# A two-block network on one core: attention stages by pairs of row halves, forget sums by way of DRAM, fewer norm sums on TensorE

## The chip, the core and the metric

The kernel runs on one core of one Trainium2 chip, as one launch. The metric is the device time of that launch in microseconds (us). Everything is float32: there is one sequence of 256 tokens with 1,024 channels (272 tokens in the second block, which puts 16 meta tokens in front).

## The reference, cut to what matters

```python
# block 1: modulation, gated delta rule and banded attention side by side, then a layer norm,
# a gated FFN with a 3-tap convolution, and a second layer norm
h = x * (1.0 + scale_t) + shift_t
proj = h @ w_in                                  # 1024 x 9232
o_a = gated_deltanet(qkv_a, z_a, beta_raw, a_raw, ...)   # 8 heads, chunks of 64
#   decay[i, j] = exp(g[i] - g[j]) for j <= i, g = cumsum of the log gates in a chunk
o_b = chunk_band_attention(q_b, k_b, v_b, rel_bias)      # 16 heads of 64
mix = (gate_a * (o_a @ w_branch_a) + gate_b * (o_b @ w_branch_b)) @ w_o
x = layernorm(ALPHA * x + gate_t * mix, ln1_g, ln1_b)
ffn = conv_ffn(x * (1.0 + scale_f) + shift_f)
x = layernorm(ALPHA * x + gate_f * ffn, ln2_g, ln2_b)
# block 2: two layers
for i in range(2):
    xn = rms_norm(h, attn_norm[i])
    gq, gk, gv, gr, glr, fq, fk, fv, ff = split(xn @ w_in[i])
    o_gla = gla_chunk_causal(gq, gk, gv, log_a)          # 4 heads, key width 64, 5 chunks
    log_f = log_sigmoid(ff + b_forget[i])
    c = cumsum(log_f)                                    # one sum per head and token
    logits = fq @ fk.T / 8 + c[query] - c[key], masked   # 8 heads of width 64
    o_fox = softmax(logits) @ fv
    o_gla, o_fox = rms norms per head, o_gla * silu(gr)
    h = h + concat(o_gla, o_fox) @ w_out[i]
    h = h + conv_ffn(rms_norm(h, ffn_norm[i]))
return rms_norm(h, final_norm)[:, 16:]
```

## The kernel before, in words

**Tiles.** Activations lie with channels on the partitions: a [1024 x 256] activation is eight tiles of 128 x 256 (128 x 272 in block 2), numbered k = 0 to 7. A weight matrix is cut into *units* of 128 output channels; there are 367. For each unit SyncE's queue loads up to 512 KB into one of six buffers `raw_weights`, ScalarE rounds them into `weights_hi` (`split_hi`, L1812), VectorE subtracts to get the rest, `weights_lo` (`split_lo`, L2222). The activations are split the same way. A unit is then up to eight steps of three TensorE matmuls (hi by hi, hi by lo, lo by hi; helper `mm`, L1443) into one PSUM bank of its own, out of eight. An *evacuation* takes the bank out. All other matmuls are plain f32 and come from the same line, transposes from L1446.

**Order.** A Python function `plan()` lays out the order of all stages on all engines before the program is built. It keeps eight banks and a time for each stage kind (`LASTS`), and each engine then runs its list in order, waiting on semaphores. `put`/`do` append a stage, `need` waits for others, `grab`/`give` take and free a bank, `room()` says how many banks units may hold. An engine never skips ahead in its list.

**Raw units.** At a norm, the factor that depends on the sum over all channels is not known until every tile is there. A few of the first units after a norm therefore run on tiles that are not yet normalized (`raw_tile`: `xr_hi` on ScalarE, `xr_lo` on VectorE) and their results are scaled afterwards in the bank (`ln_rescale`, `meta_rescale`, `rescale` on VectorE). `RAW_UNITS` says how many: three at most norms, six at the second layer norm (units 165 to 170).

**Norms.** Sums over channels are TensorE matmuls with a matrix of ones: `x_sum` per tile. A layer norm is `x_sum` over the eight tiles, then `ln_center`, `ln_square`, `ln_sum` (eight matmuls), `ln_rsqrt` and `ln_scale`, each on two tiles at a time, then per tile `hf_scale`, `x_hi` and `x_lo` after the first norm (`ln1`), or `ln_out` and a further root-mean-square norm after the second (`ln2`, site `rms`). At the sites that sum squares, GpSimd adds up the first `PRE` = 6 squares (`pre_sum`, L2763), so that three matmuls are left.

**Attention of block 2.** Heads are 64 wide. `spread` (L2118) puts each head of a pair alone into a 128-row tile whose other half is zero (`fox_zero`); row 64 or 0 of that half carries ones in the queries and the negated forget sums in the keys, so that one 128-row matmul gives q·k minus c of the key. `fox_c` (two DMAs) brings the sums into those rows. `fox_scores` (PE, per head, three pieces) then `fox_max` (DVE: adds c of the query and the mask, takes the maximum), `fox_exp`, `fox_recip`, `fox_scale` (GpSimd, L2811), `fox_turn`, `fox_keep`, `fox_out`. The gated linear attention is `gla_u` per chunk, `gla_state`, `gla_o` per head.

**Delta stage of block 1.** For a group of two heads `dg_gb` broadcasts the gate sums to all partitions: two matmuls of 256 columns into one bank, and four of 128 columns into a second one, `dg_gc`, for `dg_decays`.

## Time and profile before

| What | Value |
|---|---|
| three timed runs | 1365.16 to 1366.92 us, median 1366.9 |
| the profiled execution | 1366.58 us, span 1364.8 us |
| TensorE (PE) busy | 1312.9 us, 96% of the span |
| VectorE (DVE), ScalarE (ACT), GpSimd (POOL) busy | 68%, 57%, 37% |
| mean granted TensorE clock | 0.985 of full speed |
| loaded from HBM | 219.06 MB, 161 GB/s over the span |

PE counts as busy while any matmul is under way; matmuls overlap in the array, so a matmul's listed length is its latency, and its cost is the distance between starts. A row of the timeline has the start in us from the span's start, the length, engine, line, operation, output <- inputs, and for PE the size of the array used and the shape of the moving tensor; "xN" says how many records a row merges (an f32 matmul has two records), and "[t <- engine tile line]" how long the engine stood idle before it and who ended that.

### The profile page before, as it was taken

Reading aid. Unit: us, or ns where it says so; the run is one execution under the profiler, and the core shown is the slowest. Engines: PE = TensorE matmul, PEld = TensorE weight load, DVE = VectorE, ACT = ScalarE, POOL = GpSimd, SP = SyncE. Lnnn points to the kernel's source line nnn. Section 1 sums busy time; section 2 is a strip of 40 time slices with the busy share of each in tenths; the row PEclk is TensorE's granted clock in tenths of the full one; section 3 lists DMA queues with packets and bytes.
Section 4 is the critical chain, followed back from the end, with each engine's and each line's share of the span. In section 5 each row is a group of like instructions: output and inputs, shape, how many; then the busy total and the mean of one; then the engine's idle time right before and its main releaser. Section 6 shows DMA issues by size and latency. Waiting matters only on the chain.

```text
span 1364.8 us, 27661 instructions
## 1 busy us (share of the span) xinstructions
PE 1312.9 (96%) x11272; PEld 1255.5 (92%) x11272; DVE 924.4 (68%) x1536; ACT 782.1 (57%) x1460; POOL 502.0 (37%) x521
## 2 busy tenths in 40 slices
PE   6898999999999799999899999999999999999997
PEld 6898888888999799999887989999999898999997
DVE  6886685866466797767784458667578445876765
ACT  2554655644564565645667567546468656764643
POOL 0699999892032241302125031304042403140403
PEclk9899999999999999999989999999999999999999
DMA  9766544452555256665413345555554243566551
GB/s 384 260 225 225 188 160 133 152 159 79 170 185 175 89 171 212 187 180 155 148 51 105 125 137 164 178 172 181 153 177 146 85 132 102 178 191 187 182 164 58
DMA packets 63502, 221.92 MB, mean 163 GB/s; under 512 B 7904, under 2 KB 10000, under 8 KB 62352
## 3 DMA queue, kind: packets, MB, share of 16 engines
q1 hardware_dynamic: 63376, 220.15, 50.6%
q8 instruction: 90, 1.47, 0.4%
q14 instruction: 36, 0.29, 0.1%
HBM read 219.06 MB, written 1.05 MB: 161 GB/s over the span
## 4 chain that ended last, share of the span: by engine, by line
PE 84%; POOL 7%; DVE 5%; ACT 1%; DMA 1%; SPq 1%; issue 1%; DVEq 0%; POOLq 0%; ACTq 0%
PE bank L1443 81%; POOL w_ada_late L2774 3%; PE bank L1446 2%; POOL arena L2776 2%; DVE weights_lo L2222 2%; DVE arena L2230 1%; SPq L1391 1%; POOL arena L2811 1%; DMA arena<-in_w_early 1%; DMA w_ada_late<-in_w_late 0%; ACT arena L1806 0%; DVE residual L2230 0%; POOL arena L2772 0%; DVE residual L2222 0%; DVE small L2686 0%
## 5 line engine op out<-in xcount | busy, mean ns | idle before, releaser
L2222 DVE TENSOR_TENSOR weights_lo<-raw_weights,weights_hi 128x1024 fp32r<-128x1024 f32 (+1 forms) x367 | 456.8, 1248 | 233.6 <-ACT weights_hi L1812 233.2
L1812 ACT CAST weights_hi<-raw_weights 128x1024 fp32r<-128x1024 f32 (+1 forms) x367 | 378.5, 1033 | 373.4 <-PE bank L1443 363.9
L1443 PE MATMUL bank<-hin_hi,weights_hi 128*128 128x256 f32 (+2 forms) x1576 | 469.0, 298 | 9.7 <-POOL hin_lo L2741 4.4
L1443 PE MATMUL bank<-hin_hi,weights_lo 128*128 128x256 f32 (+2 forms) x1576 | 452.6, 287 | 0.0
L1443 PE MATMUL bank<-hin_lo,weights_hi 128*128 128x256 f32 (+2 forms) x1576 | 451.5, 286 | 0.0
L1443 PE MATMUL bank<-u_hi,weights_hi 128*128 128x256 f32 (+3 forms) x1312 | 379.6, 289 | 9.5 <-POOL u_lo L2741 6.4
L1443 PE MATMUL bank<-u_lo,weights_hi 128*128 128x256 f32 (+3 forms) x1312 | 373.2, 284 | 0.0
L1443 PE MATMUL bank<-u_hi,weights_lo 128*128 128x256 f32 (+3 forms) x1312 | 373.1, 284 | 0.0
L1443 PEld LDWEIGHTS bank<-hin_hi,weights_hi 128*128 128x128 f32 x1576 | 302.8, 192 | 20.1 <-issue 10.7
L1443 PEld LDWEIGHTS bank<-hin_lo,weights_hi 128*128 128x128 f32 x1576 | 302.9, 192 | 1.2 <-issue 0.5
L1443 PEld LDWEIGHTS bank<-hin_hi,weights_lo 128*128 128x128 f32 x1576 | 302.6, 192 | 0.0
L1443 PEld LDWEIGHTS bank<-u_hi,weights_hi 128*128 128x128 f32 x1312 | 248.3, 189 | 13.4 <-POOL u_lo L2741 6.6
L1443 PEld LDWEIGHTS bank<-u_lo,weights_hi 128*128 128x128 f32 x1312 | 248.0, 189 | 1.0
L1443 PEld LDWEIGHTS bank<-u_hi,weights_lo 128*128 128x128 f32 x1312 | 247.9, 189 | 0.0
L2230 DVE SCALAR_TENSOR_TENSOR arena<-bank,parameters,arena 128x255 f32<-128x255 f32 (+4 forms) x360 | 173.4, 484 | 43.0 <-ACT arena L1806 36.6
L2791 POOL TENSOR_TENSOR arena<-arena 128x256 f32<-128x256 f32 (+2 forms) x66 | 54.3, 823 | 335.6 <-DVE arena L2230 335.6
L2741 POOL TENSOR_TENSOR hin_lo<-arena,hin_hi 128x256 fp32r<-128x256 f32 (+2 forms) x86 | 84.0, 983 | 160.1 <-ACT hin_hi L2022 58.3
L2774 POOL TENSOR_SCALAR w_ada_late<-w_ada_late,parameters 128x256 f32<-128x256 f32 x112 | 139.8, 1249 | 4.8 <-DMA w_ada_late<-in_w_late 4.8
L1443 PE MATMUL bank<-arena 64*64 64x64 f32 (+11 forms) x1904 | 126.9, 251 | 0.6 <-ACT arena L1995 0.3
L1443 PEld LDWEIGHTS bank<-arena 64*64 64x64 f32 (+4 forms) x1904 | 100.7, 144 | 22.2 <-issue 8.8
L2776 POOL TENSOR_TENSOR arena<-arena,w_ada_late 128x256 f32<-128x256 f32 x112 | 96.0, 857 | 9.3
L1806 ACT ACTIVATE arena<-bank,parameters 128x256 f32<-128x256 f32 (+2 forms) x172 | 92.6, 542 | 3.0 <-DVE bank L2226 1.7
(148 smaller groups left out, 1077.7 us busy)
## 6 DMA issues: line engine op xcount, KB each, us to landing
raw_weights<-in_weights SPq DMA_DIRECT2D x343, 512.0 KB, 3.7
w_ada_late<-in_w_late SPq DMA_DIRECT2D x32, 512.0 KB, 3.8
raw_weights<-in_weights SPq DMA_DIRECT2D x24, 384.0 KB, 3.0
arena<-in_w_early SPq DMA_DIRECT2D x8, 1024.0 KB, 11.6
arena<-in_bias SPq DMA_DIRECT2D x8, 256.0 KB, 3.6
residual<-in_x SPq DMA_DIRECT2D x1, 1024.0 KB, 13.9
out_x<-residual SPq DMA_DIRECT2D x8, 128.0 KB, 2.0
constants<-in_consts SPq DMA_DIRECT2D x1, 952.0 KB, 15.5
```

Source lines behind the costliest of these rows:

```text
L1391: e.dma_start(walpha[0:GLA_LOW, :].rearrange("p (l n) -> p l n", l=LAYERS), ins["w_alpha_up_2"].rearrange("l p n -> p l n")).then_inc(S["o ...
L1443: return e.matmul(dst, left, right, start=start, stop=stop, skip_group_check=skip)
L1446: return e.transpose(dst, src, C("ident", rows, rows=rows))
L1806: return e.activation(dst, src, f, **kw)
L1812: e.copy(unit_hi(i), unit_raw(i)).then_inc(S["split_hi"], 1)
L2222: return e.tensor_tensor(dst, a, b, op)
L2230: return e.scalar_tensor_tensor(out=dst, in0=a, scalar=s, in1=b, op0=op0, op1=op1)
L2741: return e.tensor_tensor(dst, a, b, ALU.subtract)
L2774: e.tensor_scalar(w, w, cact[:, k:k + 1], None, ALU.mult).then_inc(S["late_sum"], 1)
L2776: e.tensor_tensor(total, total, w, ALU.add).then_inc(S["late_sum"], 1)
L2791: e.tensor_tensor(y, y, sg[:, n, 0:T], ALU.mult).then_inc(S["ffn_mul"], 1)
L2811: e.tensor_scalar(x, x, rsum[0:w, c + p:c + p + 1], None, ALU.mult).then_inc(S["fox_scaled"], 1)
```

## The change

1. **Scores by pairs.** `spread` copies both heads of a pair at once, `fox_scores` runs per pair: for each of three pieces one matmul on rows 0 to 63 and one on rows 64 to 127, into two banks. `fox_zero` is gone. `gla_u` (two chunks at a time) and `gla_o` (two heads) go the same way.
2. **Forget sums by way of DRAM.** SyncE writes the 8 x 272 sums to DRAM, waits for that, and reads them back to all 128 partitions (1.1 MB). GpSimd adds the mask to them, per head in three pieces (`fox_base`), where `fox_max` then adds the scores.
3. **Fewer norm sums.** `PRE` is now given for each site. At `ln1` and `("down", 0)` six tiles are added on GpSimd and three matmuls are left of eight; at both `out` sites and `("down", 1)` all eight are added, and one matmul is left of three. `ln_sum` takes squares 6 and 7 and the sum of the others, which GpSimd adds two tiles wide (`ln_add`): four matmuls of eight.
4. **Layer norms.** Raw tiles 4 to 7 wait for the last `ln_square`. After `ln1` the raw units' rescaling waits for the last `hf_scale`; at the other norms the last raw units' rescaling waits for `norm_x` 3 (at the second layer norm the last four, at norms with three raw units the last one).
5. **Seven raw units** at the second layer norm, and `room()` up to seven banks.
6. **`dg_gb`** loses the four matmuls of 128 columns; `dg_decays` reads the first bank by row halves, in six operations where there were four.

```diff
-RAW_UNITS = {"hf": 3, ("attn", 0): 6, ("attn", 1): 3, ("ffn", 0): 3, ("ffn", 1): 3}
+RAW_UNITS = {"hf": 3, ("attn", 0): 7, ("attn", 1): 3, ("ffn", 0): 3, ("ffn", 1): 3}
-PRE = 6
+PRE = {"ln1": 6, "rms": 6, ("down", 0): 6, ("down", 1): 8, ("down", 2): 6, ("out", 0): 8, ("out", 1): 8}
...
-        return min(3 + len(self.parked), 6)
+        return min(3 + len(self.parked), 7)
...
             o.parked.add(i)
+            if v == "hf":
+                yield from need(("hf_scale", KD - 1))
...
             if v != "hf":
                 yield from need(("rms_rsqrt", v))
+                raw = [j for j, un in enumerate(o.units) if un["raw"] == v]
+                if i not in raw[:len(raw) - 4]:
+                    yield from need(("norm_x", v, 3))
...
     def raw_ready(v, k):
         yield from need(("fold", v, 6))
+        if k >= 4:
+            yield from need(("ln_square", "ln1" if v == "hf" else "ln2", 3))
...
+    def forget_spread(l):
+        yield o.now + 2.2
+        put("fox_spread", l)
+        o.lands(("fox_c_there", l), 5.0)
...
+    def fox_base(l, h):
+        yield from need(("fox_c_there", l))
+        if h >= NFOX:
+            yield from need(("fox_out", l, (h - NFOX) // 2))
+        yield from do("fox_base", l, h)
...
             def fox_c(l):
                 sp.wait_ge("forget_v", 6 * l + 4)
...
-                for r, row in enumerate(EXTRA):
-                    e.dma_start(by_parity(fkx)[row:row + 1, r, :, :], thin[4 * r:4 * r + 4, 4, :]).then_inc(S["fox_c"], 16)
+                e.dma_start(forget_out[:, :], thin[0:8, 4, :]).then_inc(S["fox_c"], 16)
+
+            def fox_spread(l):
+                sp.wait_ge("fox_c", 32 * l + 16)
+                e.dma_start(fsum, forget_out.rearrange("h t -> (h t)").rearrange("(o n) -> o n", o=1).broadcast_to([P, FOX_HEADS * LEN2])).then_inc(S["fox_c"], 16)
...
-                for hh in range(2):
-                    for r in range(2):
-                        t = mm(c[half(r), hh * P:(hh + 1) * P], C("ident", 1, rows=8, at=2 * g + hh).broadcast_to([8, CH]), rows[:, r])
...
             def ln_sum(v, a):
...
-                for k in (2 * a, 2 * a + 1):
-                    t = mm(b[:, 0:SEQ], C("ones"), sq[:, k, 0:SEQ], k == 0, k == KD - 1)
+                for k in ((6, 7), (0, 1))[a]:
+                    t = mm(b[:, 0:SEQ], C("ones"), sq[:, k, 0:SEQ], k == 6, k == 1)
...
+            def gla_o(l, i):
+                b = [enter("gla_o", l, 2 * i + r) for r in range(2)]
...
-                    t = mm(b[:, a:a + n], hist[o0:o0 + 64, 2 * c + i, :], gq[o0:o0 + 64, i, a:a + n])
+                    for r in range(2):
+                        t = mm(b[r][:, a:a + n], hist[half(r), 2 * c + i, :], gq[half(r), i, a:a + n])
...
-                pe.wait_ge("fox_c", 16 * 2 * (l + 1))
                 for at_, (a, w), n, tile, mask_at in PIECES:
-                    t = mm(b[0:w, at_:at_ + n], fqx[:, h, a:a + w], fkx[:, h, 0:n])
+                    for r in range(2):
+                        t = mm(b[r][0:w, at_:at_ + n], fq[half(r), j, a:a + w], fk[half(r), j, 0:n])
...
-                    stt(L[0:w, at_:at_ + n], b[0:w, at_:at_ + n], cq, C("fox_mask", n, rows=w, at=mask_at), ALU.add, ALU.add).then_inc(S["fox_max"], 1)
+                    stt(L[0:w, at_:at_ + n], b[0:w, at_:at_ + n], cq, L[0:w, at_:at_ + n], ALU.add, ALU.add).then_inc(S["fox_max"], 1)
...
+            def ln_add(v, a):
+                total = sq[:, 0:2, 0:SEQ]
...
+                e.tensor_tensor(total, total, sq[:, 2 * a:2 * a + 2, 0:SEQ], ALU.add).then_inc(S["ln_add"], 1)
...
+            def fox_base(l, h):
+                L = fl[:, h % NFOX, :]
+                pool.wait_ge("fox_c", 32 * (l + 1))
...
+                    e.tensor_tensor(L[0:w, at_:at_ + n], fsum[0:w, FORGET_ROW[h], 0:n], C("fox_mask", n, rows=w, at=mask_at), ALU.add).then_inc(S["fox_base"], 1)
```

**DVE after the first layer norm, before.** `bank<-bank,w_ada_late` is `ln_rescale` of a raw unit, `bank<-bank` its `rescale`, `residual<-residual,w_ada_late` is `ln_scale`, `arena<-residual,w_ada_late` is `hf_scale`, `u_lo` the last step to a normalized tile.

```order
L2222 TENSOR_TENSOR bank<-bank,w_ada_late 128x256
L2222 TENSOR_TENSOR residual<-residual,w_ada_late 128x2x256
L2227 TENSOR_SCALAR arena<-residual,w_ada_late 128x256 x2
L2222 TENSOR_TENSOR bank<-bank,w_ada_late 128x256
L2222 TENSOR_TENSOR weights_lo<-raw_weights,weights_hi 128x1024
L2222 TENSOR_TENSOR u_lo<-arena,u_hi 128x256
L2230 SCALAR_TENSOR_TENSOR arena<-bank,parameters,arena 128x255
L2230 SCALAR_TENSOR_TENSOR arena<-bank,parameters,arena 128x254
L2226 TENSOR_SCALAR bank<-bank 128x256
```

The same engine and place in the changed kernel, up to the last tile:

```order
L2253 TENSOR_SCALAR arena<-residual,w_ada_late 128x256
L2248 TENSOR_TENSOR weights_lo<-raw_weights,weights_hi 128x1024
L2253 TENSOR_SCALAR arena<-residual,w_ada_late 128x256 x2
L2248 TENSOR_TENSOR u_lo<-arena,u_hi 128x256
L2248 TENSOR_TENSOR bank<-bank,w_ada_late 128x256 x3
L2248 TENSOR_TENSOR u_lo<-arena,u_hi 128x256
L2252 TENSOR_SCALAR bank<-bank 128x256 x3
L2256 SCALAR_TENSOR_TENSOR arena<-bank,parameters,arena 128x255
```

The three raw units' rescaling and their convolution taps (128x255, 128x254) have moved from between the tiles to behind the last `hf_scale`.

**DVE after the second layer norm, before.** `bank<-bank,arena` 128x16 and 128x256 are the two parts of one raw unit's rescaling, `arena<-residual,parameters,arena` is `norm_x`.

```order
L2222 TENSOR_TENSOR bank<-bank,arena 128x16
L2230 SCALAR_TENSOR_TENSOR bank<-bank,arena 128x256
L2222 TENSOR_TENSOR bank<-bank,arena 128x16
L2230 SCALAR_TENSOR_TENSOR bank<-bank,arena 128x256
L2230 SCALAR_TENSOR_TENSOR arena<-residual,parameters,arena 128x272 x4
L2222 TENSOR_TENSOR bank<-bank,arena 128x16
L2230 SCALAR_TENSOR_TENSOR bank<-bank,arena 128x256
```

In the changed kernel, from the third rescaling on:

```order
L2248 TENSOR_TENSOR bank<-bank,arena 128x16
L2256 SCALAR_TENSOR_TENSOR bank<-bank,arena 128x256
L2256 SCALAR_TENSOR_TENSOR arena<-residual,parameters,arena 128x272 x4
L2248 TENSOR_TENSOR bank<-bank,w_ada_late 128x256
L2252 TENSOR_SCALAR arena<-arena,small 8x272
L2252 TENSOR_SCALAR arena<-bank,parameters 128x272
L2248 TENSOR_TENSOR weights_lo<-raw_weights,weights_hi 128x1024
```

Five rescalings stood ahead of the first `norm_x`, now three do; the other four of seven follow it.

**PE at the first scores of layer 0, before:** per head three pieces on 128 rows.

```order
L1443 MATMUL bank<-hin_hi,weights_lo 128x272
L1443 MATMUL bank<-arena 128x272
L1443 MATMUL bank<-arena 128x144
L1443 MATMUL bank<-arena 16x16
L1443 MATMUL bank<-arena 128x272
```

In the changed kernel:

```order
L1471 MATMUL bank<-hin_hi,weights_lo 128x272
L1471 MATMUL bank<-arena 128x272 x2
L1471 MATMUL bank<-arena 128x144 x2
L1471 MATMUL bank<-arena 16x16 x2
L1471 MATMUL bank<-hin_hi,weights_hi 128x272
```

Each piece now stands twice in a row, once for each head of the pair.

## Rows read from the trace of the kernel before

**Rows 1.** The page's first part: busy us, share of the span, instructions.

```profile
PE 1312.9 (96%) x11272; PEld 1255.5 (92%) x11272; DVE 924.4 (68%) x1536; ACT 782.1 (57%) x1460; POOL 502.0 (37%) x521
```

**Rows 2.** Stretches at both layer norms: length, busy us, PEclk, DMA share, GB/s.

```profile
445.00:484.00 39.00, 31.51 (x222) 29.28 (x221) 29.93 (x56) 24.79 (x44) 7.87 (x12) 0.96 0.26 82
679.00:687.00 8.00, 3.07 (x13) 1.77 (x12) 7.30 (x21) 7.75 (x21) 2.24 (x2) 0.67 0.37 120
687.00:695.00 8.00, 8.00 (x33) 7.05 (x33) 5.89 (x11) 4.54 (x10) 2.01 (x3) 0.50 0.17 62
```

**Rows 3.** Timeline of PE in the `w_o` units: one `x_sum`.

```profile
440.82 0.59 PE L1443 MATMUL bank<-residual,constants 128*128 128x256 f32 x2
...
441.37 0.28 PE L1443 MATMUL bank<-u_lo,weights_hi 128*128 128x256 f32 x1
```

**Rows 4.** Timeline of PE in layer 1: the scores of two heads.

```profile
1037.64 2.05 PE L1443 MATMUL bank<-arena 128*128 128x272 f32 x12
...
1039.85 0.29 PE L1443 MATMUL bank<-hin_lo,weights_hi 128*128 128x272 f32 x1
```

**Rows 5.** Timeline of PE in the delta stage: `band_scores` of one pair, on row halves.

```profile
170.30 0.28 PE L1443 MATMUL bank<-hin_hi,weights_lo 128*128 128x256 f32 x1
170.51 0.93 PE L1443 MATMUL bank<-arena 64*128 64x128 f32 x8
...
171.59 0.28 PE L1443 MATMUL bank<-hin_lo,weights_hi 128*128 128x256 f32 x1
```

**Rows 6.** Timeline of PE in layer 0: `gla_u` of one chunk, then `gla_o` of one head.

```profile
767.03 0.65 PE L1443 MATMUL bank<-arena 64*64 64x128 f32 x8
...
767.85 0.29 PE L1443 MATMUL bank<-hin_lo,weights_hi 128*128 128x272 f32 x1
...
783.74 1.32 PE L1443 MATMUL bank<-arena 64*128 64x16 f32 x10
...
785.23 0.29 PE L1443 MATMUL bank<-u_lo,weights_hi 128*128 128x272 f32 x1
```

**Rows 7.** Timeline of PE in the delta stage: one `dg_gb`.

```profile
155.20 1.71 PE L1443 MATMUL bank<-arena,constants 8*128 8x256 f32 x12
...
157.06 0.28 PE L1443 MATMUL bank<-hin_lo,weights_hi 128*128 128x256 f32 x1
```

**Rows 8.** Timelines at the first layer norm: ACT at `ln_rsqrt`, PE at its longest wait.

```profile
458.20 0.47 ACT L1806 ACTIVATE w_ada_late<-bank,small 128x256 f32<-128x256 f32 x1 [3.72 <-PE bank L1443]
474.31 0.39 PE L1443 MATMUL bank<-u_hi,weights_hi 128*128 128x256 f32 x1 [2.47 <-POOL u_lo L2741]
```

**Rows 9.** Timelines at the second layer norm: ACT at `rms_rsqrt`, DVE at the rescalings, PE.

```profile
678.94 0.49 ACT L1806 ACTIVATE arena<-bank,small 128x272 f32<-128x272 f32 x1 [2.57 <-PE bank L1443]
680.04 0.17 DVE L2222 TENSOR_TENSOR bank<-bank,arena 128x16 f32<-128x16 f32 x1
682.42 1.73 DVE L2230 SCALAR_TENSOR_TENSOR arena<-residual,parameters,arena 128x272 f32<-128x272 f32 x4
686.53 0.57 PE L1443 MATMUL bank<-hin_hi,weights_hi 128*128 128x272 f32 x1 [2.04 <-POOL hin_lo L2741]
```

**Rows 10.** Layer 0: `fox_c`, first `fox_max`, `fox_scale`, `fox_turn`; a `pre_sum` PE waits for.

```profile
691.72 1.36 SPq L1426 DMA_DIRECT2D arena<-arena  x2
701.95 0.49 DVE L2230 SCALAR_TENSOR_TENSOR arena<-bank,small,constants 128x272 f32<-128x272 f32 x1
713.60 7.21 POOL L2811 TENSOR_SCALAR arena<-arena,small 128x272 f32<-128x272 f32 x7 [23.27 <-DVE small L2691]
717.27 0.85 PE L1446 MATMUL bank<-constants,arena 128*128 128x128 f32 x6
813.93 0.70 PE L1443 MATMUL bank<-arena,constants 128*128 128x272 f32 x2 [0.66 <-POOL arena L2763]
```

**Rows 11.** The page's DMA issues: size and us to landing.

```profile
raw_weights<-in_weights SPq DMA_DIRECT2D x343, 512.0 KB, 3.7
...
constants<-in_consts SPq DMA_DIRECT2D x1, 952.0 KB, 15.5
```

More of the change, by code:

```diff
@@ L112 @@
 DVE half_gate merged_b merged dg_qk_unit dg_decays dg_qe dg_am dg_qkt dg_kwd dg_lm dg_xx dg_vb dg_vn dg_state dg_o_sum dg_o_scaled dg_o_gain
-DVE fox_zero mix ln_center ln_scaled ffn_taps down norm_x forget_v gla_v gla_kd gla_state no_gain fox_max fox_recip final
-POOL ln_res pre_sum x_lo_even u_lo oa_lo merged_lo late_sum ffn_mul no_gate fox_scaled
+DVE mix ln_center ln_scaled ffn_taps down norm_x forget_v gla_v gla_kd gla_state no_gain fox_max fox_recip final
+POOL ln_res pre_sum x_lo_even u_lo oa_lo merged_lo late_sum ffn_mul no_gate fox_base fox_scaled
 PE unit ada_cols delta_turn band_scores band_turn band_out vb_turn dg_norm dg_gb dg_kk dg_turned
@@ L583, in spread @@
         return evac
-    def fox_zero():
-        yield from need(*[("x_lo_even", "hf", k) for k in range(0, KD, 2)])
-        for i in range(6):
-            yield from do("fox_zero", i)
-            yield o.now + 4.0
     def scaled(l, name, n0=0):
@@ L903, in summed @@
     def summed(site):
-        return len(order.get(site, ())) == KD and len(sums[site]) in (KD, KD - PRE + 1) and o.done(*[("x_sum", site, k) for k in sums[site]])
+        return len(order.get(site, ())) == KD and len(sums[site]) == KD - PRE[site] + 1 and o.done(*[("x_sum", site, k) for k in sums[site]])
     def layer_norm(v):
@@ L915, in layer_norm @@
         yield from grab(("ln_sum", v))
-        for a in range(4):
-            yield from need(("ln_square", v, a))
-            yield from do("ln_sum", v, a)
+        yield from need(("ln_square", v, 3))
+        yield from do("ln_sum", v, 0)
+        yield from need(("ln_add", v, 2))
+        yield from do("ln_sum", v, 1)
         r = yield from do("ln_rsqrt", v)
@@ L1090, in plan @@
     go(late())
-    go(fox_zero())
     for pair in range(B_HEADS // 2):
@@ L1720, in gla_k_turn, with gla_u @@
                 t.then_inc(S["layer_turned"], 1)
-            def gla_u(l, c):
-                j = 0 if c == 0 else 1 + (c - 1) // 2
-                r0 = 0 if c == 0 else CH * ((c - 1) % 2)
-                n = META if c == 0 else CH
-                b = enter("gla_u", l, c)
+            def gla_u(l, i):
+                chunks = (0,) if i == 0 else (2 * i - 1, 2 * i)
+                n = META if i == 0 else CH
+                b = [enter("gla_u", l, c) for c in chunks]
                 pe.wait_ge("gla_k_kept", 4 * (l + 1))
@@ L2164, in no_square @@
                 if tile < GLA_HEADS:
-                    act.wait_ge("gla_o", at("gla_o", l, tile))
+                    act.wait_ge("gla_o", at("gla_o", l, tile // 2))
                 else:
```

196 lines of the change are left out of this document (104 added, 92 removed).

## The prediction, made before the changed kernel ran

> **What bounds the kernel now.** I read the page's first part first: PE is busy for 96% of the span, 1312.9 of 1364.8 us, and no other engine above 68% [rows 1]. So a TensorE instruction that goes is worth its whole price, unless PE would only wait longer for the same thing; and about 52 us of idle PE are all that shorter waits can give. Then I looked by stretches for where those 52 us lie. At the first layer norm PE is idle for 7.5 us (39.00 less 31.51), at the second for 4.9 us of 8 (8.00 less 3.07), and right behind the second it runs for 8 us without a gap but at a granted clock of 0.50, the lower of its two levels [rows 2]. Those are the two places that edit 4 and 5 touch. The rest (the start, the end, small waits in attention) is out of the change's reach or small.
>
> A matmul's cost is the distance from its start to the next one's, less the normal distance of a unit's matmul, 0.12 us. All prices below are worked out so, from the start of a stage's first row to the start of the second unit matmul behind it.
>
> **What goes from PE.**
> - *Norm sums.* One `x_sum` of 256 columns: 441.37 - 440.82 - 0.12 = 0.43 us [rows 3]; with 272 columns 0.46. `ln1` and `("down", 0)` lose five each: 4.3. The two `ln_sum` lose four each: 3.4. Three sites lose two of 272 columns each: 2.8. Together 10.5 us.
> - *`dg_gb`.* 157.06 - 155.20 - 0.12 = 1.74 us [rows 7] for two matmuls of 256 columns and four of 128. The two that stay are of the size of an `x_sum`, 0.43 each; with 0.09 for the step into another array size (next item) 0.95 stay, and four stages save 0.8 each: 3.2 us.
> - *Scores.* Two heads on 128 rows: 1039.85 - 1037.64 - 0.12 = 2.09 us [rows 4]. The nearest row for row halves is `band_scores`: 384 columns on each half took 171.59 - 170.51 - 0.12 = 0.96 us, and the step from 170.30 to 170.51 is 0.21 where 0.12 is normal, so 0.09 for the switch [rows 5]. A pair here has 432 columns per half: 0.96 x 432 / 384 = 1.08, and with switch and three pieces I take 1.13. Bounds: 1.05 (the row itself) and 2.09 (halves one after the other). Saved 0.96 a pair, eight pairs in two layers: 7.7 us.
> - *`gla_u`, `gla_o`.* One chunk of `gla_u` costs 767.85 - 767.03 - 0.12 = 0.70, one head of `gla_o` 785.23 - 783.74 - 0.12 = 1.37 [rows 6], each 0.09 more with the switch. For two chunks side by side I take 0.80 (a chunk and a little; bounds 0.79 and 1.23), for two heads of `gla_o`, which has short matmuls of 16 columns where issue counts more than columns, 1.9 (bounds 1.46 and 2.9). `gla_u` then saves 0.8 four times, 3.2 us, `gla_o` 1.0 four times, 4.1.
>
> Sum on PE: 10.5 + 3.2 + 7.7 + 3.2 + 4.1 = 28.7 us.
>
> The Trainium skill, TensorEngine Tiling (Array Packing), Key Properties, speaks against the row halves: "Changing tiling mode (not just tile) drains the TensorE". The trace agrees that a switch costs something and puts it at 0.09 us; by the rule alone, at a whole listed latency of 0.28 us instead, 16 pair stages switched in and out would give back 16 x 2 x 0.2 = 6 us, and the sum would end at 1340.
>
> **What is added elsewhere.** GpSimd, busy for 37% [rows 1], gets `fox_base` (24 pieces in each layer), `ln_add` and more `pre_sum`. ScalarE's copies get fewer. None of it lies on PE's path but in three places.
> - *Out and down sites.* With eight squares added on GpSimd instead of six, the last two are added one after the other before PE's one matmul. PE waits for a `pre_sum` there already, 0.66 us at 813.93; a GpSimd piece of this width takes about 1.03 us by the mean of `fox_scale`'s, 7.21 for seven [rows 10]. Of the two adds, 2.06 us, I estimate that three quarters lie beside units that PE still has, so that 0.53 us is left at each of three sites: of 2.8 us saved 1.6 are given back (bounds: nothing, and 6.2 with both adds bare).
> - *Forget sums of layer 0.* Before, the sums go out at 691.72 and the first `fox_max` starts at 701.95 [rows 10]. After, they are there 2 us sooner (second layer norm, below): 689.7. Then the write and the wait for it, 2.2, the reading of 1.1 MB, 6.5, and the three pieces of the first `fox_base`, 1.6 (by the same 1.03 a piece, but only one of the three is 272 wide, the others 144 and 16). That makes 700.0, and 6.5 is an estimate between 3.7 (a load of 512 KB) and 15.5 (952 KB while all start-up loads run) [rows 11]; DMA is used for 17% there [rows 2], so I lean to the low end. From the first `fox_max` to the first `fox_turn` it was 717.27 - 701.95 = 15.3 us, with `fox_recip` behind five maxima; behind four it is about 11. So the chain is ready at 711. PE would be there at 709 (717.27 less 6.4 and two pairs of scores). It waits 2.0 us (bounds: 0 and 11). Behind `fox_max` on VectorE stand `split_lo` steps of weights, which have several units of lead. On SP the wait holds up weight loads for some 2 us, against six buffers of 3 us each. In layer 1 I cost the trip at nothing: the same idle queue covers it, and 9 us of delay if it doesn't.
> - *End of the gated attention.* Two banks at once are taken where one was; 0.8 us given back by estimate, bounds 0 and 1.6.
>
> The Trainium skill, DMA: Bandwidth & Descriptors, fits a transfer as 2.0 us plus its bytes over 436 KB per us. By that the reading would take an estimated 4.6 us and the first layer would hardly wait, 1332 in the end; the rows of loads, 3.7 us for 512 KB, agree with the form (3.2) but are a little above.
>
> **Norm stages.**
> - *First layer norm.* Before, `ln_rsqrt` starts at 458.20, and the last tile arrives at 474.31 after PE has waited 2.47 for it alone [rows 8]: VectorE does three units' rescaling and taps between the tiles. Those go behind, the squares come before the raw tiles, and `ln_sum` is shorter: I estimate `ln_rsqrt` at 455 and the last tile at 467, 7.3 us sooner. PE can't take all of it: the unit after next needs a bank that the held evacuations free late, 1.4. The net 5.9 holds the four `ln_sum` (1.7) counted already, so 4.2 us of the 7.5 idle are new.
> - *Second layer norm.* `rms_rsqrt` at 678.94, then five rescalings from 680.04 to 682.42, 0.48 each, before `norm_x`; PE's normal stream starts at 686.53 [rows 9]. Two rescalings fewer give 1.0, the shorter `ln_sum`, less what `ln_add` takes, 1.0: 2.0 sooner. A seventh raw unit fills 24 x 0.127 = 3.05 us of what was idle. The stretch at clock 0.50 behind it follows 4.9 us of idleness [rows 2]; it costs about 4.4 us in all, and with a shorter idle time before it I take 1.3 back. Of 6.4, 1.7 are `ln_sum` again: 4.7 new. Rescaled later, the held banks could stop PE; with seven of eight banks that is a risk of 1 to 2 us.
>
> **Sum.** 28.7 + 4.2 + 4.7 - 1.6 - 2.0 - 0.8 = 33.2. From the profiled execution's 1366.58, which is 0.3 below the median of the runs, that is 1333.4, against the median 1334.
>
> **Rivals.**
> 1. *The norm stages keep their waits*: what VectorE no longer does between tiles, GpSimd's or ScalarE's own rates (PE's waits of 2.47 and 2.04 end on a GpSimd step [rows 8, 9]) set. For it: both releasers are GpSimd. Against: in the order the VectorE steps stood ahead of those. Then 28.7 - 4.4 = 24.3: 1342.
> 2. *Row halves don't run side by side at this shape.* Then scores and the gated attention save nothing: 33.2 - 15.0 = 18.2: 1348. Against: the `band_scores` rows.
> 3. *The DRAM trip is late in both layers*: at the 15.5 us of the 952 KB row, 9 us each: 1334 + 18 = 1352, and VectorE, which waits in order at `fox_max`, would let `weights_lo` run late. Against: the queue is nearly idle there.
> 4. *Slower*: the same mechanism further on. Each us that the reading takes beyond 6.5 is a us for PE in each layer, since nothing else is ready in its list. To be 2.7 us slower than before it takes 36 us, 18 a layer: a reading of 24.5 us or more, 45 KB per us, which no row here shows.
> 5. *No change*: the whole gain eaten up, 16 us a layer; the same mechanism just short of that.
>
> **Numbers.** My forecast (gain of 25 to 42 us, 1325 to 1342): 0.72. Rival 1: 0.12. Rival 2: 0.05. Rival 3: 0.06. Slower: 0.03. No change: 0.02. The predicted time is that of the sum, 1334. The range 1325 to 1350 holds the forecast but for its tails, rivals 1 and 2 and part of 3. Faster by over 0.2%, which is about what these runs tell from no change: 0.72 + 0.12 + 0.05 + 0.06 = 0.95.
>
> **What the profile after would show.** Scores of a pair at about 1.1 us from start to next unit, on 64 rows; `dg_gb` at 1; PE's busy time near 1283 (1312.9 less 28.7 and the 1.3 of clock) and its idle time near 48. `ln_rsqrt` to last tile in about 12 us instead of 16. The stretch at 0.50 behind the second layer norm begins earlier and is shorter. PE's first `fox_turn` with a wait of some 2 us that ends on GpSimd. I'd be wrong if the pair took over 1.8 us, if VectorE stood at the first `fox_max` for many us with a DMA as what ends the wait, or if PE's waits at the norms just moved behind the held evacuations.

## The result

The changed kernel takes 1350.24 us (median of four runs, 1346.03 to 1354.93) against 1366.61 before: a ratio of 0.9886, 95% interval 0.9872 to 0.9900. It is faster by 16.4 us, half of the 33 forecast, and a quarter of a microsecond above the range. The profiled execution took 1350.19 us (span 1348.4).

The page's first part, answering to [rows 1]:

```profile
PE 1288.9 (96%) x11192; PEld 1234.7 (92%) x11192; DVE 934.4 (69%) x1541; ACT 771.4 (57%) x1444; POOL 549.7 (41%) x589
```

PE's busy time fell by 24.0 us, but its idle time rose, from 51.9 to 59.5 us, where I had it fall to 48. So the work went, and new waits came.

To see where, I counted unit matmuls in the timelines of PE: both traces have 8,664, and every stretch between the same two counts holds the same unit work. Below and in the expectations "88" means the start of matmul 88 x 24. The predicted differences are sums of the prediction's own terms: 2.15 of sums and 5.9 for the first norm; 2.15 and 6.4 for the second, half of the scores (3.85), of `gla_u` and `gla_o` (3.65) and 0.4 of a site, less 2.0 and 0.4, in layer 0; 3.85, 3.65 and 0.8 less 0.4 behind it. All in us, measured from the starts in the two traces:

| Stretch | What lies in it | before | after | predicted | measured |
|---|---|---|---|---|---|
| start to 68 | delta stage, banded attention | 360.44 | 360.49 | -3.2 | +0.1 |
| 68 to 88 | units only | 56.86 | 56.86 | 0 | 0 |
| 88 to 108 | first layer norm | 75.16 | 70.98 | -8.05 | -4.2 |
| 108 to 156 | units only | 136.65 | 136.65 | 0 | 0 |
| 156 to 208 | second layer norm, attention of layer 0 | 224.75 | 218.26 | -14.05 | -6.5 |
| 208 to 303 | layer 0's second half, attention of layer 1 | 333.70 | 328.04 | -7.9 | -5.7 |
| 303 to 360 | units only | 164.09 | 164.11 | 0 | 0 |

Where there are only units, both kernels run alike to 0.02 us. All that is missing lies in four places.

**PE's prices held.** Timelines of PE in the changed kernel, for [rows 4], [rows 6] and [rows 7]: the scores of a pair, `gla_u` of two chunks, `gla_o` of two heads, `dg_gb`, each with the second unit matmul behind it (and the last one ahead of the scores).

```profile
687.45 0.29 PE L1471 MATMUL bank<-hin_hi,weights_lo 128*128 128x272 f32 x1
687.66 1.12 PE L1471 MATMUL bank<-arena 64*128 64x272 f32 x12
...
688.95 0.29 PE L1471 MATMUL bank<-hin_lo,weights_hi 128*128 128x272 f32 x1
...
1098.76 0.67 PE L1471 MATMUL bank<-arena 64*64 64x128 f32 x16
...
1099.59 0.29 PE L1471 MATMUL bank<-hin_lo,weights_hi 128*128 128x272 f32 x1
...
1115.40 1.33 PE L1471 MATMUL bank<-arena 64*128 64x16 f32 x20
...
1116.88 0.28 PE L1471 MATMUL bank<-u_lo,weights_hi 128*128 128x258 f32 x1
...
154.52 1.12 PE L1471 MATMUL bank<-arena,constants 8*128 8x256 f32 x4
...
155.80 0.29 PE L1471 MATMUL bank<-hin_lo,weights_hi 128*128 128x256 f32 x1
```

By the same rule (distance less 0.12) a pair of scores takes 1.17 us, two chunks 0.71, two heads of `gla_o` 1.36 and `dg_gb` 1.16. Two chunks or two heads side by side take no longer than one did (0.70 and 1.37). The forecasts held 0.09 for the switch ahead of each stage; with it the prices are 1.26 (forecast 1.13), 0.80 (0.80), 1.45 (1.9) and 1.25 (0.95). PE then saves 8 x (2.09 - 1.26) = 6.6 for the scores, which had no switch before, 4 x (2 x 0.79 - 0.80) = 3.1 for `gla_u`, 4 x (2 x 1.46 - 1.45) = 5.9 for `gla_o`, 4 x (1.74 - 1.16) = 2.3 for `dg_gb`, which had its switch before too, and 10.5 for the sums as priced in the prediction: 28.4 us, where 28.7 was forecast.

**First layer norm.** The windows that answer to [rows 2], with a stretch of low clock in it, then timelines of ACT (`ln_rsqrt`), DVE and PE:

```profile
445.00:484.00 39.00, 33.13 (x238) 32.06 (x237) 35.49 (x60) 27.46 (x49) 11.65 (x14) 0.91 0.36 115
479.00:482.00 3.00, 3.00 (x16) 3.00 (x16) 2.93 (x6) 1.02 (x2) 0.00 (x0) 0.53 0.93 262
```

```profile
454.39 0.47 ACT L1834 ACTIVATE w_ada_late<-bank,small 128x256 f32<-128x256 f32 x1 [1.97 <-PE bank L1471]
```

```profile
472.29 4.61 DVE L2256 SCALAR_TENSOR_TENSOR arena<-bank,parameters,arena 128x255 f32<-128x255 f32 x10
476.82 2.35 DVE L2248 TENSOR_TENSOR weights_lo<-raw_weights,weights_hi 128x1024 fp32r<-128x1024 f32 x2
```

```profile
478.18 0.37 PE L1471 MATMUL bank<-u_hi,weights_hi 128*128 128x256 f32 x1 [2.08 <-DVE weights_lo L2248]
```

`ln_rsqrt` comes at 454.39 (forecast 455, [rows 8] 458.20), and the waits between the tiles are gone. But ten convolution taps of held and new units stand in a block of 4.61 us ahead of two `weights_lo`; PE waits 2.08 us for the first of them and then runs near half clock (0.53, the third number from the end of a window's row) for three microseconds.

**Layer 0.** SP's timeline: the write of the forget sums and their reading; then GpSimd's `fox_base` of five heads, DVE beside it, PE with a window around its waits, and the group of VectorE's `hin_lo` subtracts there.

```profile
684.60 0.31 SPq L1450 DMA_DIRECT2D forget_sums<-arena  x1
685.93 0.34 SPq L1454 DMA_DIRECT2D arena<-forget_sums  x1
```

```profile
692.27 7.93 POOL L2844 TENSOR_TENSOR arena<-arena,constants 128x272 f32<-128x272 f32 x15 [3.59 <-DMA arena<-forget_sums]
```

```profile
693.80 4.52 DVE L2248 TENSOR_TENSOR hin_lo<-arena,hin_hi 128x272 fp32r<-128x272 f32 x2
698.25 0.49 DVE L2256 SCALAR_TENSOR_TENSOR arena<-bank,small,arena 128x272 f32<-128x272 f32 x1
```

```profile
694.58 0.39 PE L1471 MATMUL bank<-hin_hi,weights_hi 128*128 128x272 f32 x1 [2.52 <-DVE hin_lo L2248]
698.38 0.59 PE L1471 MATMUL bank<-hin_hi,weights_hi 128*128 128x272 f32 x1 [2.78 <-DVE hin_lo L2248]
```

```profile
694.00:704.00 10.00, 6.63 (x34) 5.62 (x35) 9.48 (x17) 5.60 (x16) 6.20 (x14) 0.66 0.00 1
```

```profile
L2248 DVE TENSOR_TENSOR hin_lo<-arena,hin_hi x4: 424/575/3879, 681.1 to 694.4; 128x272 fp32r<-128x272 f32 x4
...
  PE bank L1471: 5.3, 2
```

The reading back from DRAM took as long as forecast: 692.27 - 685.93 = 6.3 us (6.5; the other estimate, 4.6, was 1.7 short). What I had not seen is what runs beside `fox_base`: two subtracts of 0.42 us each, the last two tiles of the normalized activations, took 4.52 us together, one of them 3.88 (shortest, median, longest in the last group). PE waited 5.3 us for them, and a stretch at half clock followed. The `fox_max` at 698.25, which reads a bank and one operand in SBUF, took its usual 0.49 while `fox_base` still ran.

### The profile page after: what moved, and what is told of

Same layout as the page of the kernel before. It is cut to its first block, busy times and chain, and to the rows that moved or that the text cites. A ratio compares the mean times of both kernels' runs of the same rounds, so it can differ in the third digit from the quotient of the medians.

```text
span 1348.4 us, 27576 instructions
## 1 busy us (share of the span) xinstructions
PE 1288.9 (96%) x11192; PEld 1234.7 (92%) x11192; DVE 934.4 (69%) x1541; ACT 771.4 (57%) x1444; POOL 549.7 (41%) x589
## 3 DMA queue, kind: packets, MB, share of 16 engines
q1 hardware_dynamic: 63664, 222.38, 51.9%
q8 instruction: 89, 1.46, 0.4%
## 4 chain that ended last, share of the span: by engine, by line
PE 76%; POOL 11%; DVE 8%; DMA 2%; ACT 2%; SPq 1%; issue 1%; DVEq 0%; POOLq 0%; ACTq 0%
PE bank L1471 73%; POOL w_ada_late L2806 5%; POOL arena L2808 4%; DVE weights_lo L2248 2%; PE bank L1474 2%; DVE arena L2256 2%; POOL arena L2804 1%; ACT arena L1834 1%; SPq L1417 1%; POOL arena L2844 1%; POOL arena L2851 1%; DMA arena<-in_w_early 1%; DVE residual L2256 1%; DVE hin_lo L2248 1%; DMA w_ada_late<-in_w_late 1%
## 5 line engine op out<-in xcount | busy, mean ns | idle before, releaser
L2823 POOL TENSOR_TENSOR arena<-arena 128x256 f32<-128x256 f32 (+2 forms) x66 | 49.6, 751 | 339.1 <-DVE arena L2256 339.1
L1471 PE MATMUL bank<-arena 64*64 64x64 f32 (+10 forms) x1904 | 112.9, 254 | 0.0
L1471 PEld LDWEIGHTS bank<-arena 64*64 64x64 f32 (+4 forms) x1904 | 89.2, 145 | 21.5 <-issue 11.0
L2808 POOL TENSOR_TENSOR arena<-arena,w_ada_late 128x256 f32<-128x256 f32 x112 | 100.0, 893 | 9.3
```

Source lines behind the costliest of these rows:

```text
L1471: return e.matmul(dst, left, right, start=start, stop=stop, skip_group_check=skip)
L2808: e.tensor_tensor(total, total, w, ALU.add).then_inc(S["late_sum"], 1)
L2823: e.tensor_tensor(y, y, sg[:, n, 0:T], ALU.mult).then_inc(S["ffn_mul"], 1)
```

## The experiments

Twelve kernels ran. The whole time of one kernel differs by up to 9 us between its runs, more than several of the effects, so each is read first from its stretch on PE and then from the median.

**e1, `fox_base` behind the last subtracts.** In the plan and on GpSimd:

```diff
-        yield from need(("fox_c_there", l))
+        yield from need(("fox_c_there", l), ("x_lo_odd", ("attn", l), 5), ("x_lo_odd", ("attn", l), 7))
...
                 pool.wait_ge("fox_c", 32 * (l + 1))
+                pool.wait_ge("x_lo_odd", max(at("x_lo_odd", ("attn", l), k) for k in (5, 7)))
```

> The changed kernel with one edit: GpSimd's fox_base waits until VectorE's last two x_lo_odd steps (tiles 5 and 7) are done. In the changed kernel those two steps took 0.6 and 3.9 us (0.42 elsewhere) while fox_base ran beside them, and PE waited 2.52 and 2.78 us for them in layer 0, with a half-clock stretch behind. Theory A (GpSimd adds with two operands in SBUF hold up VectorE's subtracts): the steps take 0.42 to 0.6 us, both waits of PE go, unit 176 starts 5 to 8 us sooner against unit 160 than in the changed kernel, and the time is about 1343. Rival B (the steps are late for another reason, such as their own inputs): they stay over 2 us, no change, 1350. Rival C (fox_max is later by as much): waits come back at the first fox_turn, gain under 2 us.

1344.4 us (1342.94 to 1346.9). 160 to 176 took 72.76 us against 78.01, 160 to 208 201.67 against 206.23. The same group of `hin_lo`, and the page's first part:

```profile
L2248 DVE TENSOR_TENSOR hin_lo<-arena,hin_hi x4: 424/432/435, 678.4 to 691.1; 128x272 fp32r<-128x272 f32 x4
```

```profile
PE 1285.8 (96%) x11192; PEld 1232.4 (92%) x11192; DVE 931.5 (69%) x1541; ACT 771.9 (58%) x1444; POOL 552.8 (41%) x589
```

A window of e1 from ahead of PE's waits on, and DVE's timeline a little behind the subtracts:

```profile
687.00:707.00 20.00, 17.39 (x140) 16.04 (x141) 17.77 (x43) 13.27 (x40) 11.84 (x18) 1.00 0.31 101
```

```profile
695.08 2.66 DVE L2248 TENSOR_TENSOR weights_lo<-raw_weights,weights_hi 128x1024 fp32r<-128x1024 f32 x1
```

Theory A holds, rival B falls. Part of rival C is there: of the waits of 5.3 us 1.85 stays, and 0.75 and 0.9 appear later. The plan also puts PE's first scores some units later here, with the same work in all. So of the 4.6 us between 160 and 208 only 1.8 are waits of PE; most of the rest is the half-clock stretch behind them, which the changed kernel has (0.66 in the window above) and e1 doesn't (1.00). The adds now hold up something else, a `weights_lo` that takes 2.66 us in place of 1.2.

**e2, `fox_base` with one operand**, in the same place; the mask is left out.

```diff
-                    e.tensor_tensor(L[0:w, at_:at_ + n], fsum[0:w, FORGET_ROW[h], 0:n], C("fox_mask", n, rows=w, at=mask_at), ALU.add).then_inc(S["fox_base"], 1)
+                    e.tensor_scalar(L[0:w, at_:at_ + n], fsum[0:w, FORGET_ROW[h], 0:n], 1.0, None, ALU.mult).then_inc(S["fox_base"], 1)
```

> The changed kernel with fox_base as a multiplication by 1.0 of one SBUF operand, in the same place; the mask is left out of the attention scores. Theory A1 (it is GpSimd's second SBUF operand that holds VectorE up): the two x_lo_odd steps fall to 0.42 to 0.6 us, PE's two waits in layer 0 go, 1343 to 1345. Rival A2 (any GpSimd operation beside them does it): a step stays over 1.5 us and PE still waits over 2 us there. Rival B (another reason): no change at all, 1350.

1342.68 us (1339.63 to 1344.97); 160 to 176 in 73.62 us, 160 to 208 in 201.83, with PE's order of the changed kernel row for row. The group of `hin_lo`, GpSimd's timeline, and a `weights_lo` of DVE beside it:

```profile
L2248 DVE TENSOR_TENSOR hin_lo<-arena,hin_hi x4: 426/430/535, 679.3 to 692.0; 128x272 fp32r<-128x272 f32 x4
```

```profile
690.98 9.03 POOL L2844 TENSOR_SCALAR arena<-arena 128x272 f32<-128x272 f32 x15 [4.05 <-DMA arena<-forget_sums]
```

```profile
696.55 1.20 DVE L2248 TENSOR_TENSOR weights_lo<-raw_weights,weights_hi 128x1024 fp32r<-128x1024 f32 x1
```

GpSimd is as long at it (9.03 us for 15 pieces), at the same time, and VectorE's subtracts take 0.43 to 0.54. So it is neither GpSimd at work nor the moment but the second SBUF operand of its adds: A1 holds, A2 falls. (With the operand the kind of operation changed too, an add of two tiles for a multiplication of one; no run parts the two.) The other runs bear it out: all twelve kernels whose `fox_base` adds two operands have a `weights_lo` of 2.60 to 2.67 us somewhere, beside those adds, where the longest of the kernel before is 1.79 and the longest of e2 1.80.

**e3, the delta stage as before.** `dg_gb` with its four small matmuls and second bank, `dg_decays` in four operations:

```diff
-                    t = mm(b[:, hh * SEQ:(hh + 1) * SEQ], C("ident", 1, rows=8, at=2 * g + hh).broadcast_to([8, P]), g_rows)
+                    mm(b[:, hh * SEQ:(hh + 1) * SEQ], C("ident", 1, rows=8, at=2 * g + hh).broadcast_to([8, P]), g_rows)
+                for hh in range(2):
+                    for r in range(2):
+                        t = mm(c[half(r), hh * P:(hh + 1) * P], C("ident", 1, rows=8, at=2 * g + hh).broadcast_to([8, CH]), rows[:, r])
...
```

> The changed kernel with dg_gb and dg_decays of the delta stage as before (six matmuls, two banks). Theory (PE's work goes there, but the end of the delta stage is set by chains that GpSimd holds, busy 91% of that stretch): unit 68 starts within 0.7 us of the changed kernel's 360.5, the time within 1.5 us of it. Rival (the saving of 3.2 us is real and something else in block 1 costs 3): unit 68 starts 3 us later, 1353.

1350.18 us (1348.12 to 1351.29), the changed kernel's time; 68 starts at 360.61. But in other runs with the new `dg_gb` it started anywhere between 357.66 and 361.39, so one trace says little; e10 takes it up again. The run showed something else. DVE's timeline in layer 0:

```profile
691.86 4.14 DVE L2675 TENSOR_TENSOR_SCAN arena<-constants,arena 128x272 f32<-128x272 f32 x1
```

This time the sum over tokens stood beside `fox_base` and took 4.14 us; the same operation took 0.72 just ahead of it. PE waited 7.32 us in one piece. Which operation is caught changes from run to run, and e4 shows that it can be none.

**e4, no hold at the first layer norm.**

```diff
-            if v == "hf":
-                yield from need(("hf_scale", KD - 1))
```

> The changed kernel without the rule that the raw units' rescaling after the first layer norm waits for the last hf_scale. Theory (what the hold gives between the tiles is lost again when ten taps of held units stand ahead of the weights_lo of unit 104, where PE waits 2.08 us and then runs at half clock): unit 108 starts within 1.5 us of the changed kernel's 488.3; total 1349 to 1352. Rival (the hold is worth the 4.2 us of the prediction): unit 108 starts at 492 or later, 1354.

1348.37 us (1345.54 to 1352.87). 88 to 108 took 72.41 us against 70.98 with the hold and 75.16 before: as it was placed the hold was worth 1.4 us, at the edge of the theory and far from the 4.2 of the rival. Both traces have two half-clock stretches of 3.4 us there. With PE's order of the changed kernel and the same wait of 2.1 us, e8 has one (69.34 us) and e3 none (68.69), so what the hold is worth in one execution hangs on the clock too.

In layer 0 the reading landed later in this execution, and `fox_base` began just behind the subtracts:

```profile
694.33 0.79 DVE L2246 TENSOR_TENSOR hin_lo<-arena,hin_hi 128x272 fp32r<-128x272 f32 x2
695.46 7.83 POOL L2842 TENSOR_TENSOR arena<-arena,constants 128x272 f32<-128x272 f32 x15 [5.87 <-DMA arena<-forget_sums]
```

PE waited 1.87 us for them (e1: 1.85), and 160 to 208 took 203.10: without that meeting most of the cost is gone, although the order of PE and GpSimd there is that of the changed kernel.

**e5, the held units behind `weights_lo`.** On top of e1:

```diff
             if v == "hf":
+                raw = [j for j, un in enumerate(o.units) if un["raw"] == v]
                 yield from need(("hf_scale", KD - 1))
+                if i != raw[0]:
+                    yield from need(("split_lo", raw[0] + 7))
```

> The kernel of e1 with one edit in VectorE's order at the first layer norm: of the three held raw units the second and third are rescaled only after the weights_lo of unit 104; PE's order stays the same row for row. Theory (in the changed kernel what the hold gave is lost where weights_lo of unit 104 stands behind ten taps): PE's wait of 2.1 us before unit 104 falls under 0.7, the half-clock stretch behind it goes, and units 88 to 108 take 67.5 to 69 us in place of 71.0; total about 1341 to 1342. Rival (the wait only moves, to a bank that the held units free later): 70.5 to 71.5 us.

1341.56 us (1340.52 to 1342.75), a ratio to before of 0.9828 (0.9813 to 0.9842). 88 to 108 took 67.14 us, a little under the theory's 67.5 and 8.02 less than before, where the prediction had 8.05. DVE's timeline at the place of the ten taps:

```profile
470.96 1.90 DVE L2259 SCALAR_TENSOR_TENSOR arena<-bank,parameters,arena 128x255 f32<-128x255 f32 x4
472.77 0.75 DVE L2251 TENSOR_TENSOR bank<-bank,w_ada_late 128x256 f32<-128x256 f32 x2
473.44 1.22 DVE L2251 TENSOR_TENSOR weights_lo<-raw_weights,weights_hi 128x1024 fp32r<-128x1024 f32 x1
474.57 1.00 DVE L2259 SCALAR_TENSOR_TENSOR arena<-bank,parameters,arena 128x255 f32<-128x255 f32 x2
475.48 0.49 DVE L2255 TENSOR_SCALAR bank<-bank 128x256 f32<-128x256 f32 x1
475.88 1.22 DVE L2251 TENSOR_TENSOR weights_lo<-raw_weights,weights_hi 128x1024 fp32r<-128x1024 f32 x1
```

The `weights_lo` stand between the taps, PE doesn't wait from 468 on, and no stretch of low clock follows. The rival falls. Against e8 (69.34), which has the wait and no low clock behind it, that is 2.2 us for the wait; against e1 (71.03) it is 3.9, so the low clock cost 1.7.

**e6, six squares on GpSimd again** at both out sites and the second down site, on top of e1.

```diff
-PRE = {"ln1": 6, "rms": 6, ("down", 0): 6, ("down", 1): 8, ("down", 2): 6, ("out", 0): 8, ("out", 1): 8}
+PRE = {"ln1": 6, "rms": 6, ("down", 0): 6, ("down", 1): 6, ("down", 2): 6, ("out", 0): 6, ("out", 1): 6}
```

> The kernel of e1 with six squares added on GpSimd at both out sites and the second down site, as before, and three matmuls on PE there instead of one. Theory (two more adds on GpSimd in a row, 1.2 us each, put off the factor by as much as PE saves, since PE waits for the normalized tiles behind it: 1.57 us at 1157 and 0.58 at the sum itself): units 262 to 303 and 160 to 208 take the same within 0.5 us each. Rival (the sums are worth their price on PE, 0.9 us a site): each gets 0.7 to 1.2 us longer, the total 2 to 3 us.

1345.2 us (1343.8 to 1346.58). 176 to 208 took 128.65 us (e1: 128.91), 208 to 303 326.93 (328.03). With six squares and three matmuls these stretches are 0.3 and 1.1 us shorter: taking the sums from PE cost 1.4 us where I had it gain 1.2. That is neither the theory (no difference) nor the rival (longer), and it rests on these two traces; the medians are 0.8 us apart the other way. 160 to 176 was 3.4 us longer here, with an order unchanged, since PE's clock was lower at the raw units. The same window in e6, then in e1:

```profile
646.00:654.00 8.00, 6.68 (x29) 6.57 (x29) 8.00 (x13) 6.32 (x13) 2.63 (x2) 0.57 0.13 51
```

```profile
646.00:654.00 8.00, 6.24 (x41) 5.84 (x42) 8.00 (x13) 6.46 (x14) 2.62 (x2) 1.00 0.15 62
```

**e7, no hold at the second layer norm and behind; e8, six raw units and six banks**, both on top of e1.

```diff
-                raw = [j for j, un in enumerate(o.units) if un["raw"] == v]
-                if i not in raw[:len(raw) - 4]:
-                    yield from need(("norm_x", v, 3))
```

```diff
-RAW_UNITS = {"hf": 3, ("attn", 0): 7, ("attn", 1): 3, ("ffn", 0): 3, ("ffn", 1): 3}
+RAW_UNITS = {"hf": 3, ("attn", 0): 6, ("attn", 1): 3, ("ffn", 0): 3, ("ffn", 1): 3}
...
-        return min(3 + len(self.parked), 7)
+        return min(3 + len(self.parked), 6)
```

> The kernel of e1 without the rule that the last raw units' rescaling waits for norm_x 3 at the second layer norm and the norms behind it; seven raw units stay. Forecast by the prediction's step: each rescaling ahead of norm_x costs 0.48 us, so that units 160 to 176 take 1.5 to 2.5 us more than the 72.8 of e1. Rival (PE's start there is bounded by something else, such as its bank or GpSimd's hin_lo): within 0.7 us of it.

> The kernel of e1 with six raw units at the second layer norm and at most six banks, the holds staying. Forecast by the prediction's step: one raw unit of 3.05 us less to fill the wait for the norm, so that PE's wait before the normal stream grows by 2 to 3 us, units 160 to 176 take 2 to 4.5 us more with the clock. Rival (PE then waits less elsewhere, the unit is only moved): within 1 us of e1.

e7: 1345.54 us (1341.56 to 1346.85), 160 to 176 in 74.94 (e1: 72.76). e8: 1345.39 (1342.1 to 1347.31), 160 to 208 in 204.12 (201.67). Both differences, 2.2 and 2.45 us, agree with the prediction's steps, but e6 shows that the clock alone can make 3.4 us there. Against e5, whose raw units lost as much to the clock as theirs (73.73 and 202.66), they are 1.2 and 1.5 us, between the prediction's steps and the rivals. They support the steps in direction and don't settle them.

**e9, the edits of e1 and e5 and six squares at the out site of layer 1; e10, e9 with the delta stage as before.** Beside the diffs above:

```diff
-PRE = {"ln1": 6, "rms": 6, ("down", 0): 6, ("down", 1): 8, ("down", 2): 6, ("out", 0): 8, ("out", 1): 8}
+PRE = {"ln1": 6, "rms": 6, ("down", 0): 6, ("down", 1): 8, ("down", 2): 6, ("out", 0): 8, ("out", 1): 6}
```

> The edits of e1 and e5 together, and six added squares instead of eight at the out site of layer 1 (there alone e6 was shorter: units 262 to 303 took 163.34 us against 165.10). Expected 1339 to 1341, units 262 to 303 in 163.0 to 163.8 us; the rival, that the 1.76 us of e6 came from another of its sites, would leave 165.

> e9 with dg_gb and dg_decays as before. Across the runs so far units 20 to 68 took 260.2 and 260.6 us with the old dg_gb and 254.4 to 259.7 (mean 257.0) with the new one, so the theory that nothing is gained there is in doubt. If the saving of the prediction (3.2 us) is real: 2 to 4.5 us slower than e9, about 1343. If GpSimd's chain sets the pace: within 1 us of it.

e9: 1342.41 us (1340.03 to 1342.87), e5's time within the spread; 262 to 303 in 164.97, so the site of layer 1 was not where e6 gained. What is left of its 1.1 us, 1.0, must then lie at the second down site.

e10: 1342.17 (1339.57 to 1343.42), no slower than e9; e3 was no slower than the changed kernel either. The traces say something else. From 20 to 68, the stretch that the expectation names, the three with the old `dg_gb` took 260.2, 260.6 and 261.0 us, and the eleven with the new one 254.3 to 259.9 (mean 257.0). From the start to 68 the difference is smaller, 360.44, 360.61 and 362.43 against 359.4 in the mean, as executions that reach 20 late (99.95 to 103.72 us) tend to make up for it by 68. So single traces say 1.8 to 3.6 us gained, and the medians say nothing: how much of the 3.2 came stays open.

**e11, the reading of the forget sums done twice**, on top of e9.

```diff
-                sp.wait_ge("fox_c", 32 * l + 16)
...
+                for again in range(2):
+                    sp.wait_ge("fox_c", 48 * l + 16 + 16 * again)
...
```

> e9 with the reading of the forget sums back from DRAM done twice, the second behind the first: some 6 us later at GpSimd in each layer. By the prediction's rule each us of it is a us for PE in each layer: 12 us, 1352. If there is slack (PE's next units, weights in store): 4 to 9 us in all, 1344 to 1349; hidden altogether: under 2 us.

1351.47 us (1350.42 to 1354.67), 9.1 more than e9. PE's timeline in layer 0:

```profile
699.80 0.56 PE L1475 MATMUL bank<-hin_hi,weights_hi 128*128 128x272 f32 x1 [4.66 <-DVE weights_lo L2252]
```

`fox_base` started 6.1 us later after the first issue than in the changed kernel. 208 to 303, with layer 1's reading, grew by 5.7 us, and 160 to 208, with layer 0's, by 5.4 against e10, whose raw units ran at the same clock (by 2.1 against e9, whose clock was lower there). So where the clock is alike the slope of the prediction's rule, a us of reading for a us of PE, is nearly right; the medians have 9.1 us for 12. The wait shows where I put it for the rival: DVE stands at `fox_max`, and a `weights_lo` behind it comes late.

**e12, `gla_o` by heads**, on top of e9.

```diff
-                    for r in range(2):
-                        t = mm(b[r][:, a:a + n], hist[half(r), 2 * c + i, :], gq[half(r), i, a:a + n])
+                    t = mm(b[:, a:a + n], hist[o0:o0 + 64, 2 * c + i, :], gq[o0:o0 + 64, i, a:a + n])
...
```

> e9 with gla_o head by head again, as before the change. A pair takes 1.36 us in the changed kernel and one head 1.37 before, so PE gets four times 1.46 us more: if that is worth its price, 5.8 us slower, about 1346. Rival (two heads at once only bunch what follows, PE waits 2 us in each layer for GpSimd's u_lo behind it): 1 to 3 us slower, with PE's waits for u_lo there under 1.4 us a layer, as they were before.

1344.36 us (1341.96 to 1349.8), 1.95 above e9. In the trace, which is of the slowest of the four executions, 176 to 208 took 131.64 us (e9: 128.91) and 262 to 303 167.89 (164.97): 5.65 us more. But at `gla_o` PE ran at half clock for 3.4 us in each layer, which it didn't in e9. Two windows of e12:

```profile
777.00:782.00 5.00, 5.00 (x25) 4.47 (x25) 0.66 (x2) 2.42 (x6) 1.31 (x2) 0.66 0.02 3
1115.00:1120.00 5.00, 5.00 (x25) 4.33 (x24) 0.50 (x1) 2.12 (x5) 0.77 (x1) 0.66 0.36 123
```

At half speed such a stretch costs 1.7 us by estimate (half of 3.4), so that some 2.2 of the 5.65 are left without them. Three of the four gated attentions that ran by heads have one (layer 1 of the kernel before, both layers here), none of the 24 by pairs, so it may belong to the price. PE's waits for `u_lo` fell as the rival said, from 2.06 us to 1.34 in layer 1, and the median's 1.95 lies in the rival's 1 to 3. The price of a head stands in the rows; that all of it reaches the end isn't shown.

## Why the prediction was wrong

The direction and PE's bill were right, and so was the time of the reading from DRAM. Of 33.2 us 16.9 didn't come; four things account for 12 to 14 of them.

1. **"None of it lies on PE's path but in three places."** This step failed. I priced `fox_base` by GpSimd's own time and looked for who waits for it, not for who runs beside it. Its adds read two operands in SBUF, and so do VectorE's subtracts and scans beside them: 0.42 became 3.88 us (0.72 became 4.14 in e3), and 160 to 208 took 4.6 us longer than with `fox_base` moved (e1), 1.8 of it in waits of PE and most of the rest at half clock behind them. e2 shows that the two-operand add is the cause. The Trainium skill names the conflict in GPSIMD Engine Reference, 8. Key points: the engine shares its SBUF interfaces with VectorE, with contention for VectorE's instructions in a 2-port mode "or with two SBUF inputs". The trace agrees for those (3.88 against 0.42), and `fox_max`, with one operand in SBUF, kept its 0.49; e2 adds that GpSimd's one-operand operation did no harm. I had no rival for it.
2. **First layer norm, "The net 5.9".** The mechanism was right: what VectorE did between the tiles is gone. The term for the held evacuations was wrong in kind and size: 1.4 us for a bank. What comes late is no bank but `weights_lo` of unit 104 behind ten taps, 2.1 us of waiting and 1.7 of low clock: 3.9 in all by e5. That e5 takes 8.02 us where 8.05 was forecast is in part luck: the 8.05 hold a loss of 1.4 that e5 no longer has. It is what I named last as making me wrong, "waits moved behind the held evacuations".
3. **Delta stage, "3.2 us".** `dg_gb` costs 1.25 with its switch, not 0.95, so PE saves 2.3. How much of that reaches the end is open: nothing by the medians of e3 and e10, 1.8 to 3.6 by their traces. The table's +0.1 is one execution; the others with the same order reached 68 between 357.66 and 361.39. I took PE for the bound there because it is never idle. GpSimd (the fifth engine of the row) is busy for 161 of 176 us there in the changed kernel:

```profile
124.00:300.00 176.00, 174.12 (x1992) 155.79 (x1992) 126.28 (x252) 96.53 (x219) 161.25 (x161) 0.99 0.52 171
```

   That it sets the pace is argued, not shown.
4. **Out and down sites, "1.6 given back".** It was nearer 4: of the 2.8 that PE saves nothing is left, and eight squares on GpSimd cost 1.4 us on top (e6, by its trace).

The other terms: by the rows `gla_o` takes 5.9 us from PE and not 4.1, so two heads of short matmuls overlap wholly; e12 leaves open how much of it reaches the end. The scores give 6.6 and not 7.7. The switch into row halves is again 0.09 us: 687.66 - 687.45 = 0.21 for 0.12. What the Trainium skill says in TensorEngine Tiling (Array Packing), Key Properties, that a change of tiling mode drains the engine, is in the trace no dearer than that; the 6 us of a whole latency at each switch didn't come. With the prices as measured, about 2.6 us between 156 and 208 and 0.7 between 208 and 303 stay open: waits of 0.2 to 1.9 us at `fox_turn`, `u_lo` and the normalized tiles that I didn't take apart. The wait of 2.0 us that I had put at the first `fox_turn` didn't come in the changed kernel (e1 has 0.9 at a `fox_turn`), so 2.0 more are lost elsewhere in layer 0. Of the second layer norm's terms (6.4 us) no run settles the sizes (e7, e8).

Rival 1 (norm stages keep their waits) came true in part for another reason than given: not GpSimd's rate, but VectorE's queue. With e1 and e5 the kernel takes 1341.6, in the forecast's 1325 to 1342, but with two edits that the prediction didn't have; no version that ran beat it by more than the runs differ.

## What to carry to other kernels

An operation put on an idle engine has a price for those who run beside it: list what the other engine does in that window and how many operands both read from SBUF, and give GpSimd the one-operand form where the work allows it (e2 had to leave the mask out), or a time when VectorE has nothing urgent. Evacuations that are held come back in a block: look at what stands behind the block on their engine, above all the preparation of the next weights, and let that pass first. To find a loss in a kernel of one long program, count the bound engine's own work and compare times between equal counts; stretches without a change agreed here to 0.02 us while whole runs differed by 9. Compare the granted clock of the two stretches too: two traces of the same order differed by 3.4 us through it alone.
